# Softmax attention from rounded and remainder parts in three passes, with the row division on GpSimd

## What was changed

The scores and the value products are made of high and low parts in three passes each. ScalarE rounds the blocks of queries, the keys and the values to `fp32r` (`query_high`, `keys_high`, `values_high`) and rounds the six turned tiles as it takes them out of PSUM (`turned_high`). GpSimd subtracts for the remainders of queries, keys and half of the values; VectorE subtracts for the remainders of the turned tiles (`turned_low`, which reads PSUM and the high part), of the first keys and of the other half of the values. GpSimd now divides the rows. The value product is made for half a head (two blocks of 128 queries, 256 columns) after every second round. The rows of the exponentials lie where the first keys and the rotary tables lay. Left out of the diff below are the layout of the part tiles and the tables `high_at`, `low_at` and `vector_low_at`, which hold the semaphore counts at which a part is ready. `KTILES` is 6, `TT` 768, `N` 64, `NQB` 4.

```diff
...
+        PR = [K[:, 0, :], ROPEF[:, 0:TT]]
+        STAT = ROPEF[:, TT:TT + 8].rearrange("p (a n) -> p a n", a=2)
...
             @block.tensor
             def _(pe):
                 def scores(n):
-                    h, qb = n // NQB, n % NQB
+                    m = n // (2 * NQB)
+                    pe.wait_ge(parts_low, low_at["q", n])
+                    if n == 0:
+                        pe.wait_ge(low_made, vector_low_at["k", 0])
+                    elif n % (2 * NQB) == 0:
+                        pe.wait_ge(parts_low, low_at["k", m])
                     if n >= 2:
                         pe.wait_ge(exped, n - 1)
-                    product(PS[:, (n % 2) * 1024:(n % 2) * 1024 + TT], Q[:, h, qb * P:qb * P + P], K[:, h // 2, :], TT, True, True).then_inc(s_done, 1)
-
-                def output(h):
-                    pe.wait_ge(cp0, NQB * (h + 1))
-                    pe.wait_ge(cp1, NQB * (h + 1))
-                    if h >= 2:
-                        pe.wait_ge(o_read, h - 1)
+                    o = PS[:, (n % 2) * 1024:(n % 2) * 1024 + TT]
+                    product(o, QP[:, 0, n % 3], KP[:, 0, m % 2], TT, True, False)
+                    product(o, QP[:, 0, n % 3], KP[:, 1, m % 2], TT, False, False)
+                    product(o, QP[:, 1, n % 3], KP[:, 0, m % 2], TT, False, True).then_inc(s_done, 1)
+
+                def output(i):
+                    pe.wait_ge(low_made, vector_low_at["p", 2 * i + 1])
+                    if i % 4 == 0:
+                        pe.wait_ge(parts_low, low_at["v", i // 4])
+                        pe.wait_ge(low_made, vector_low_at["v", i // 4])
+                    if i >= 2:
+                        pe.wait_ge(o_read, i - 1)
+                    o = PS[:, 3072 + (i % 2) * 512:3072 + (i % 2) * 512 + 2 * P]
                     for k in range(KTILES):
-                        last = mm(PS[:, 3072 + (h % 2) * 512:3072 + (h % 2) * 512 + 512], VT_[:, k, (h // 2) * P:(h // 2) * P + P],
-                                  PTS[:, h % 2, k, :], k == 0, k == KTILES - 1)
+                        mm(o, VHP[:, i // 4 % 2, k, :], PTP[:, 0, i % 2, k, :], k == 0, False)
+                        mm(o, VHP[:, i // 4 % 2, k, :], PTP[:, 1, i % 2, k, :], False, False)
+                        last = mm(o, VLP[:, k, :], PTP[:, 0, i % 2, k, :], False, k == KTILES - 1)
                     last.then_inc(pv_done, 1)
 
                 scores(0)
                 scores(1)
                 for n in range(N):
-                    h, qb = n // NQB, n % NQB
                     if n + 2 < N:
                         scores(n + 2)
                     pe.wait_ge(scaled, n + 1)
                     if n >= 1:
-                        pe.wait_ge(cp0, n)
-                    for k in range(4):
-                        last = nc.tensor.transpose(PS[:, 2048 + k * P:2048 + k * P + P], PR[:, n % 2, k * P:k * P + P], C("ident"))
-                    last.then_inc(tr0, 1)
-                    if n >= 1:
-                        pe.wait_ge(cp1, n)
-                    for k in range(4, KTILES):
-                        last = nc.tensor.transpose(PS[:, 2048 + k * P:2048 + k * P + P], PR[:, n % 2, k * P:k * P + P], C("ident"))
-                    last.then_inc(tr1, 1)
-                    if qb == 0 and h >= 1:
-                        output(h - 1)
-                output(NQ - 1)
+                        pe.wait_ge(low_made, vector_low_at["p", n - 1])
+                    for k in range(KTILES):
+                        last = nc.tensor.transpose(PS[:, 2048 + k * P:2048 + k * P + P], PR[n % 2][:, k * P:k * P + P], C("ident"))
+                    last.then_inc(turned_p, 1)
+                    if n % 2 == 0 and n >= 2:
+                        output(n // 2 - 1)
+                output(N // 2 - 1)
...
             @block.vector
             def _(v):
                 def maxima(n):
                     v.wait_ge(s_done, n + 1)
                     dlink(nc.vector.reduce_max(STAT[:, n % 2, 0:1], PS[:, (n % 2) * 1024:(n % 2) * 1024 + TT], AX.X))
-                    vts(STAT[:, n % 2, 1:2], STAT[:, n % 2, 0:1], -SCALE).then_inc(negmax, 1)
-
+                    vts(STAT[:, n % 2, 1:2], STAT[:, n % 2, 0:1], -SCALE).then_inc(row_stats, 1)
+
+                def turned_low(n):
+                    i, side = n // 2, slice(n % 2 * P, n % 2 * P + P)
+                    v.wait_ge(high_made, high_at["p", n])
+                    vtt(PTP[:, 1, i % 2, :, side], PS[:, 2048:2048 + TT].rearrange("p (k t) -> p k t", k=KTILES),
+                        PTP[:, 0, i % 2, :, side].bitcast(F32), ALU.subtract).then_inc(low_made, 1)
+
+                def value_low(m):
+                    v.wait_ge(high_made, high_at["v", m])
+                    if m > 0:
+                        v.wait_ge(pv_done, NQB * m)
+                    vtt(VLP[:, LAST_, :], value(m, LAST_), VHP[:, m % 2, LAST_, :].bitcast(F32), ALU.subtract).then_inc(low_made, 1)
+
+                def gated(i):
+                    v.wait_ge(pv_done, i + 1)
+                    g = G[:, i // 2, i % 2 * 2 * P:i % 2 * 2 * P + 2 * P]
+                    vtt(g, PS[:, 3072 + (i % 2) * 512:3072 + (i % 2) * 512 + 2 * P], g).then_inc(o_read, 1)
+
+                v.wait_ge(high_made, high_at["k", 0])
+                vtt(KP[:, 1, 0], K[:, 0, :], KP[:, 0, 0].bitcast(F32), ALU.subtract).then_inc(low_made, 1)
+                value_low(0)
                 maxima(0)
-                def turned(n):
-                    h, qb = n // NQB, n % NQB
-                    v.wait_ge(tr1, n + 1)
-                    if n >= 8 and qb == 0:
-                        v.wait_ge(pv_done, h - 1)
-                    nc.vector.tensor_copy(PTS[:, h % 2, 4:6, qb * P:qb * P + P],
-                                          PS[:, 2560:2560 + 2 * P].rearrange("p (k t) -> p k t", k=2)).then_inc(cp1, 1)
-                    if qb == 2 and h >= 1:
-                        v.wait_ge(pv_done, h)
-                        vtt(G[:, h - 1, :], PS[:, 3072 + ((h - 1) % 2) * 512:3072 + ((h - 1) % 2) * 512 + 512], G[:, h - 1, :]).then_inc(o_read, 1)
-
                 for n in range(N):
                     if n + 1 < N:
                         maxima(n + 1)
                     if n >= 1:
-                        turned(n - 1)
+                        turned_low(n - 1)
+                        if values_low_behind(n - 1) is not None:
+                            value_low(values_low_behind(n - 1))
                     v.wait_ge(exped, n + 1)
-                    dlink(nc.vector.reciprocal(STAT[:, n % 2, 3:4], STAT[:, n % 2, 2:3]))
-                    vts(PR[:, n % 2, :], PR[:, n % 2, :], STAT[:, n % 2, 3:4]).then_inc(scaled, 1)
-                turned(N - 1)
-                v.wait_ge(pv_done, NQ)
-                dlink(vtt(G[:, NQ - 1, :], PS[:, 3072 + 512:3072 + 1024], G[:, NQ - 1, :]))
+                    nc.vector.reciprocal(STAT[:, n % 2, 3:4], STAT[:, n % 2, 2:3]).then_inc(row_stats, 1)
+                    if n % 2 == 1 and n >= 3:
+                        gated(n // 2 - 1)
+                turned_low(N - 1)
+                gated(N // 2 - 1)
+                v.wait_ge(o_read, N // 2)
...
                 def exponentials(n):
-                    a.wait_ge(negmax, n + 1)
+                    a.wait_ge(row_stats, maximum_at(n))
                     if n >= 2:
-                        a.wait_ge(tr1, n - 1)
-                    act(PR[:, n % 2, :], PS[:, (n % 2) * 1024:(n % 2) * 1024 + TT], ACT.Exp, bias=STAT[:, n % 2, 1:2],
+                        a.wait_ge(turned_p, n - 1)
+                    act(PR[n % 2], PS[:, (n % 2) * 1024:(n % 2) * 1024 + TT], ACT.Exp, bias=STAT[:, n % 2, 1:2],
                         scale=SCALE, accum_out=STAT[:, n % 2, 2:3]).then_inc(exped, 1)
 
-                def turned(n):
-                    h, qb = n // NQB, n % NQB
-                    a.wait_ge(tr0, n + 1)
-                    if n >= 8 and qb == 0:
-                        a.wait_ge(pv_done, h - 1)
-                    act(PTS[:, h % 2, 0:4, qb * P:qb * P + P], PS[:, 2048:2560].rearrange("p (k t) -> p k t", k=4), ACT.Copy).then_inc(cp0, 1)
-
+                def turned_high(n):
+                    i, side = n // 2, slice(n % 2 * P, n % 2 * P + P)
+                    a.wait_ge(turned_p, n + 1)
+                    if i >= 2:
+                        a.wait_ge(pv_done, i - 1)
+                    act(PTP[:, 0, i % 2, :, side], PS[:, 2048:2048 + TT].rearrange("p (k t) -> p k t", k=KTILES), ACT.Copy).then_inc(high_made, 1)
+
+                keys_high(0)
+                for n in range(3):
+                    query_high(n)
+                values_high(0)
+                query_high(3)
                 exponentials(0)
                 for n in range(N):
                     if n + 1 < N:
                         exponentials(n + 1)
-                    turned(n)
+                    turned_high(n)
+                    if values_behind(n) is not None:
+                        values_high(values_behind(n))
```

(103 more changed lines are left out.)

## The computation

```python
def gqa_attend(q, k, v):
    s = jnp.einsum("bhgqd,bhkd->bhgqk", q, k) * (ATTN_HEAD ** -0.5)
    return jnp.einsum("bhgqk,bhkd->bhgqd", jax.nn.softmax(s, axis=-1), v)

def attn_mixer(h, hc, w_in, q_g, k_g, w_out, cos, sin, ctx_out):
    ...
    k_all = jnp.concatenate([kc, k.astype(jnp.float32)], axis=2)
    v_all = jnp.concatenate([vc, v.astype(jnp.float32)], axis=2)
    o = blocked_attention(q, k_all, v_all).astype(g.dtype)
    y = (o * jax.nn.silu(g)) @ w_out
```

## Baseline

| | before |
|---|---|
| time, median of 3 runs | 2809.98 us (2806.56 to 2812.57) |
| the profiled execution's own time | 2811.05 us |
| its span in the profile | 2809.2 us |
| TensorE (PE) busy | 2505.1 us, 89% |
| VectorE (DVE) busy | 1513.4 us, 54% |
| ScalarE (ACT) busy | 1124.0 us, 40% |
| GpSimd (POOL) busy | 734.6 us, 26% |
| granted TensorE clock, mean | 0.961 of full speed |

### Profiler output for the unedited kernel

The page is one execution under the profiler, slowest core; times in us unless marked ns, Lnnn a source line. Parts: engine busy times, 40 slices in busy tenths (PEclk is TensorE's granted clock), DMA queues, the critical chain, the costliest instruction groups (busy, mean ns, idle before and its releaser), DMA issues. The chain is left out here.

```text
span 2809.2 us, 64844 instructions
## 1 busy us (share of the span) xinstructions
PE 2505.1 (89%) x27904; PEld 1930.7 (69%) x27904; DVE 1513.4 (54%) x2491; ACT 1124.0 (40%) x1867; POOL 734.6 (26%) x422
## 2 busy tenths in 40 slices
PE   7998899999889895888888887889999999898997
PEld 5776577777667684677777776768788655475666
DVE  4634589862752213556566653344542466525975
ACT  4633321152453433555555543234522344322133
POOL 2422301422122225555455541110000000032132
PEclk9999999999899997999999999999999999998998
DMA  4214344424335531111111000643422100044431
GB/s 153 89 56 141 125 140 123 123 103 157 120 130 185 182 135 65 43 43 54 38 54 54 32 15 26 231 139 105 158 82 88 53 1 1 17 171 138 136 108 68
DMA packets 90280, 272.56 MB, mean 97 GB/s; under 512 B 13584, under 2 KB 14608, under 8 KB 89872
## 3 DMA queue, kind: packets, MB, share of 16 engines
q1 hardware_dynamic: 73104, 229.28, 25.2%
q10 hardware_dynamic: 16896, 39.16, 4.0%
HBM read 203.04 MB, written 36.70 MB: 85 GB/s over the span
## 5 line engine op out<-in xcount | busy, mean ns | idle before, releaser
L375 PE MATMUL ps<-h_parts_conv,w_parts_one 128*128 128x512 f32 x3168 | 582.1, 344 | 16.0 <-DVE h_parts_conv L361 12.9
L375 PEld LDWEIGHTS ps<-h_parts_conv,w_parts_one 128*128 128x128 f32 x3168 | 494.6, 191 | 106.1 <-issue 24.1
L375 PE MATMUL ps<-scratch_scan 64*64 64x64 f32 (+1 forms) x16704 | 386.0, 235 | 99.2 <-issue 53.9
L375 PEld LDWEIGHTS ps<-scratch_scan 64*64 64x64 f32 x16704 | 344.8, 137 | 149.5 <-issue 111.6
L372 ACT ACTIVATE scratch_scan<-ps 128x384 f32<-128x384 f32 (+1 forms) x656 | 263.8, 461 | 316.6 <-PE ps L375 185.8
L443 POOL TENSOR_TENSOR w_parts_one<-ring,w_parts_one 128x1024 fp32r<-128x1024 f32 x83 | 207.7, 2504 | 582.9 <-ACT w_parts_one L372 582.7
L375 PE MATMUL ps<-h_parts_attn,w_parts_rwkv_out 128*128 128x512 f32 (+1 forms) x1536 | 328.8, 372 | 2.6 <-DVE h_parts_attn L369 2.5
L375 PEld LDWEIGHTS ps<-h_parts_attn,w_parts_rwkv_out 128*128 128x128 f32 x1536 | 263.0, 189 | 61.4 <-issue 8.0
L443 POOL TENSOR_TENSOR w_parts_rwkv_out<-ring,w_parts_rwkv_out 128x1024 fp32r<-128x1024 f32 x31 | 74.6, 2409 | 813.2 <-ACT w_parts_rwkv_out L372 813.2
L369 DVE SCALAR_TENSOR_TENSOR scratch_conv<-scratch_conv,vec 128x512 f32<-128x512 f32 (+1 forms) x408 | 252.6, 689 | 0.2
L372 ACT ACTIVATE w_parts_rwkv_out<-ring 128x1024 fp32r<-128x1024 f32 x104 | 109.6, 1056 | 341.5 <-PE ps L375 315.9
(11 more groups left out here) (217 smaller groups left out, 3232.1 us busy)
## 6 DMA issues: line engine op xcount, KB each, us to landing
ring<-in_weights SPq DMA_DIRECT2D x311, 512.0 KB, 3.7
rwkv_spill<-scratch_conv ACTq DMA_DIRECT2D x64, 384.0 KB, 2.3
stream<-rwkv_spill SPq DMA_DIRECT2D x64, 384.0 KB, 3.6
scratch_conv<-scratch_conv SPq DMA_DIRECT2D x120, 103.1 KB, 2.2
scratch_conv<-scratch_conv SPq DMA_DIRECT2D x120, 67.4 KB, 2.0
x_spill<-stream ACTq DMA_DIRECT2D x16, 384.0 KB, 2.6
kept_gate<-scratch_attn ACTq DMA_DIRECT2D x64, 64.0 KB, 2.5
y_spill<-scratch_scan SPq DMA_DIRECT2D x8, 384.0 KB, 2.5
```

The source lines that it names most:

```text
L375: return nc.tensor.matmul(o, l, r, start=start, stop=stop)
```

## Timing with the edit

New time over old: 1.0352, so slower.

The changed kernel takes 2907.0 us (median of 4 runs, 2903.7 to 2911.3) against 2811.3 us before (4 runs), a ratio of 1.0352 with a 95% interval of 1.0334 to 1.0370. The profiled execution took 2911.28 us, its span is 2909.4 us. The predicted time was 2908 us.

The account below looks back on a forecast made before the run. A closed serial loop, not an engine's load, bounds 64 rounds: 317 us less 226, some 2 more ahead and 5 less behind, is +88; 11 for the lower clock gives 2908 us, range 2878 to 2950.

Parts of the forecast that it names:

- The loop before the change: Softmax rounds before: transposes, VectorE's copy, reciprocal and division, 2.7 us; with a value product once a head, 3.54 us mean.
- The loop after it: Changed softmax rounds: transposes, rounding, remainder, reciprocal, GpSimd's division and hand-offs in series, 4.95 us a round.
- the price of GpSimd's division: Row division in each changed round: 1.82 us on GpSimd, against 0.62 on VectorE.
- Rounding: ScalarE's rounding of 768 columns out of PSUM in each changed round: 0.90 us.
- the remainder's 0.96: VectorE's remainder of the turned tiles, a step of each changed round: 0.96 us.
- A quarter of the rounds at the lower clock, 11 us: TensorE's six transposes after idle gaps: 0.7 us longer in a quarter of the rounds, 11 us on top.
- The spill-over of the products: TensorE's products running past their gap in a round: more time on top of the 11 us, no size given.
- Scores and value products fit beside it: TensorE's scores and value products fit beside the 4.95 us loop of each changed round.
- the 317 forecast: Softmax stage after the change: 64 rounds of 4.95 us, 317 us, against 226 us before.
- 328 forecast with the 11 for the clock: Softmax stage after the change: 317 us for 64 rounds, with 11 us for transposes at the lower clock.
- What TensorE saves buys nothing: Changed rounds: TensorE's shorter products bring no time, as the serial loop of 4.95 us sets the round.

## Looking back

### Why the prediction was right, and where its terms were off

The main cause, as the prediction had it: the new code puts GpSimd's row division into a longer serial loop. VectorE makes the reciprocal of a round behind the remainder of the round before, so transposes, rounding, remainder, reciprocal and division follow one another, 4.39 us at the full clock; with the rounds that take longer the mean is 5.07 us against 3.55 before, 96 us in 63 rounds, while no engine is busy for more than 239 of 339 us. Three runs show it. The same instructions with the reciprocal ahead of the remainder, and GpSimd's remainders one round later, took 2846.7 us in place of 2907.0. With the division back on VectorE, where it mostly takes 0.62 instead of 1.47 us, the kernel took 2849.3 us. And the kernel before, with its division alone moved to GpSimd, took 2854.2 us against 2808.5, 0.9 us more in every round that the loop sets. The Trainium skill, TensorE: Matmul & The Clock Gate, says that VectorE, ScalarE and GpSimd work their queues off in strict order (its section "Architectural detail: the array is 16× 32×32, not 1× 128×128"). The traces agree: with the reciprocal moved ahead it was ready at 2312.37 us in one round, and GpSimd still waited until 2312.90 for the operand of the subtraction that stands ahead of the division in its program, and divided at 2313.31.

Point by point:

- The loop before the change was right: VectorE's division sets rounds of 2.1 to 2.7 us, and a value product one of 7.15 in each head; the mean is 3.55 us against the 3.54 it started from.
- The loop after it was 4.95 us by the sum and 4.39 by the trace, 36 us too much over 64 rounds. The term that was off most is the price of GpSimd's division, 1.82 us taken from an operation on two full tiles; with one value broadcast along the row it took 1.47, which makes 22 of the 36 us. Rounding was 0.81 instead of 0.90 us; the remainder's 0.96 was right.
- "A quarter of the rounds at the lower clock, 11 us" was too little: in 26 of the 64 rounds the six transposes took 1.17 to 1.54 us in place of some 0.85, and with TensorE kept busy by added products the rounds without a change of keys took 24 us less. The spill-over of the products, for which the prediction had no number, is part of it: in 21 rounds TensorE began the transposes only 0.13 to 1.08 us after the division had ended, 12.6 us in all.
- "Scores and value products fit beside it" held at the full clock only, and the change of keys was left out. In seven rounds ScalarE's rounding of 768 keys, 0.83 us, and GpSimd's remainders of these keys, 1.80, and of a query block, 0.46, stand ahead of the division, while the reciprocal is ready some 1.9 us before it: 6.17 us in place of 4.39, 12 us in all. The values' remainder adds some 0.46 us in eight rounds, 4 us.
- So the mechanism was right, and that the number came within 1 us was luck, as terms cancelled: 64 rounds of 4.39 us are 281 us against the 317 forecast; the lower clock's 24, the keys' 12 and the values' 4 make it 321, and 64 rounds of the measured mean of 5.07 are 325, against 328 forecast with the 11 for the clock. Some 4 us of the rounds stay without a name.
- "What TensorE saves buys nothing" was right: with one pass in place of three the kernel took 2911.6 us, no less than 2907.0, though in most rounds its transposes then ran at the lower clock.
- One thing the prediction didn't see is a second loop: GpSimd's remainder of a query block, which waits for the rounding of the turned tiles and then of that block, stands ahead of its next division, 3.9 us. In the changed kernel it sets only the seven rounds with a change of keys, where the keys' remainder lengthens it. With the reciprocal alone moved it sets most of the others too: the kernel still took 2877.7 us, 27 us less in the rounds and not the 113 expected.

From the first to the last round's transposes passed 223.5 us before and 319.5 us after. Of these 96 us the two changes of order, the reciprocal ahead of the remainder and GpSimd's remainders one round later, gave back 58. Of the 38 that stayed, 35 sit at the seven changes of keys, where TensorE waits about 4 us and then runs at the lower clock; the other rounds took 3.60 us in the mean, about as before the change. Whether an earlier rounding of the keys would give these back is not shown; it wasn't tried.

### What to carry to other kernels

Before work goes to an idle engine, write down for each engine the order of its instructions and the wait ahead of each, and follow one buffer around until it comes free again: a result that two engines hand to each other inside one round costs the sum of its steps, however idle the engines are. The place of one instruction can close such a loop, and a second one may lie right behind the first, as here, so look at all engines' orders at once, and at the rounds in which something extra is made. When TensorE gets less work and more gaps, price its other steps at the lower clock as well; here that was 24 of the 320 us.

### What the runs showed of the hardware

A product on GpSimd with one operand broadcast along the row took 1.47 us for 128 x 768, a subtraction of two full tiles of that size in the same stage 1.80 us. The Trainium skill, GPSIMD Engine Reference, section 3.1, gives about 2.6 cycles an element for two operands, since both come over one read port; by estimate, at the 1.2 GHz it uses there, that is 1.66 us for 768, and some dispatch. The subtraction agrees; the product with the broadcast operand is faster than that.

Fewer columns made TensorE's remaining work slower: with one pass in place of three, a third of the products' columns, the granted clock between 2220 and 2320 us fell from 0.83 to 0.54 of full speed, and six transposes took 1.54 us in 46 of the 64 rounds, 0.88 in the others; with products of constants added in TensorE's gaps it rose to 0.93.

VectorE and GpSimd slowed each other in some pairs of operations and not in others. With the division on VectorE, its 128 x 768 product took 0.62 us in most rounds, but 1.93 to 1.94 us in the seven in which GpSimd subtracted for the keys' remainder at the same time, and GpSimd's subtraction behind that took 0.77 us instead of 0.46. In the kernel with the two changes of order, VectorE's remainder of the turned tiles, which reads PSUM, ran beside GpSimd's work in 62 of 64 rounds and took 0.96 us in each.
